# Scores of two heads at a time in a neighbourhood-attention stage

## The chip, the cores and the metric

The kernel runs on one core of a Trainium2 chip. The metric is device time in microseconds (us): 3210.1 us before the change, the median of three runs (3209.25 to 3212.13). The engines are called as in the profile: PE (TensorE, the matmuls; PEld is its weight load), DVE (VectorE), ACT (ScalarE), POOL (GpSimd) and SP (SyncE, which here issues nearly all DMAs).

## The reference

One encoder layer on two sequences, 4096 and 1024 tokens of width 1024. A modulated RMS norm and a projection give queries, keys, values and gates for two groups of heads. Group A has 8 heads of width 64 and does neighbourhood attention on a grid of rows of 64 columns. Group B is a two-way retention of 4 heads of width 128. Both are gated, put side by side, projected and added to the input. The change touches group A's attention alone. Cut to that:

```python
def row_step(args):                      # one row of 64 queries, all heads
    r, q_r = args
    start = jnp.clip(r - kh // 2, 0, rows - kh)          # 8 rows of keys around row r
    k_blk = k_rows[:, :, :, k_idx]                       # 4 column blocks: 16 queries, 32 keys
    s = jnp.einsum('bhnqd,bhrnkd->bhnqrk', q_b, k_blk).astype(jnp.float32)
    s = s + bias[None]                                   # learned 2-D bias, -inf outside the window
    p = jax.nn.softmax(s.reshape(B, H, n_blk, NA_QBLK, kh * NA_KBLK), axis=-1).reshape(s.shape)
    o = jnp.einsum('bhnqrk,bhrnkd->bhnqd', p.astype(v.dtype), v_blk)
```

## The kernel before

The kernel has five stages, each a block in which every engine has a program of its own and waits on semaphores of the others: modulation, the projection for attention, the projection for retention, attention, and the output stage. The change is in the program of PE in the attention stage (`attention_stage`, L1007 on).

The work of that stage is cut like this. A strip is 8 rows of queries (QR) with the 15 rows of keys (KR) around them; there are 10 strips. A unit is one column block of one strip for a group of four heads (GH = 4): 128 queries (8 rows by 16 columns) against 15 rows of 24 or 32 key columns (KCS = 24, 32, 32, 24 for the four blocks), so 360 or 480 keys. A body is two strips (`half` 0 and 1), so UNITS = 8 units and STEPS = 32 heads. There are 5 bodies for each of the two groups of heads, 10 in all, 80 units, 320 heads. The first and the last body stand alone, the others are in hardware loops. A head of a body is called step j (or k); its unit is j // 4.

A head goes through the engines in this order:

1. `score` (PE, L1263): two matmuls, the high and the low part of the queries against the keys, into score bank j % 4. It waits until DVE has used that bank's old scores (head j-4), and at a unit's first head until POOL has placed the unit's queries.
2. `add_bias` (DVE, L1200): adds the bias from the bank into `biased` and takes the row's extreme. It waits for the scores of j, and for ACT to be done with head j-4.
3. `exponentiate` (ACT, L1163).
4. `turn` (PE, L1277): 3 or 4 transposes of the probabilities into PSUM, one for each 8 key columns. It waits for `exponentiate` of j, and for the copy that frees the PSUM bank.
5. `take_out`: copies the transposed probabilities to SBUF, even heads by ACT (L1176), odd heads by DVE (L1211).
6. `value` (PE, L1286): 6 or 8 matmuls (the pairs of passes that the profile shows) of the copied probabilities against the values. It waits for `take_out` of j.
7. `scale_unit` (DVE, L1218): once for each unit, the division by the sums.

The order of each engine is written out by hand. PE (`body`, L1305) runs the scores of the next unit's four heads at each unit's first step, and then, at each step k, `turn(k + 1)` and `value(k)`. The scores of heads 0 to 3 and `turn(0)` stand ahead of the first body. DVE (`body`, L1231) runs, for each head h of unit u, `add_bias(4u + h)`, after an odd h also `take_out(4u + h - 4)`, and after the unit's heads `scale_unit(u - 2)`. ACT (`body`, L1184) runs at each even k `take_out(k - 2)`, and at each k `exponentiate(k)`. In the last body DVE and ACT also prepare the next stage's weights, one instruction in each unit. POOL (`place_q`, L1131) places unit u's queries once all heads of unit u-2 are scored. SP (`load_qk`, L1060) loads the next queries and keys into a half once all heads of that half are scored.

Of the kernel before, what the change touches and what calls it, by code (L numbers as in the profile page):

```python
# [61 lines left out]
GH = 4  # L62
# [3 lines left out]
def at_least(eng, sem, count):  # L66

    if isinstance(count, int) and count <= 0:
        return
    eng.wait_ge(sem, count)  # L70
# [936 lines left out]
def attention_stage(nc, qT_d, kT_d, v_d, tables_d, ident, w_out, na_d):  # L1007
# [4 lines left out]
    with ExitStack() as ctx:  # L1012
# [248 lines left out]
        @block.tensor  # L1261
        def _(pe):
            def score(b, j):  # L1263
                u, h = j // GH, j % GH
                if h == 0:
                    pe.wait_ge(q_placed, 2 * (UNITS * b + u + 1))
                    if u % COLS == 0:
                        pe.wait_ge(k_in[u // COLS], 16 * (b + 1))
                at_least(pe, biased_made, STEPS * b + j - 3)
                keys = k_strip[:, u // COLS, h, :].rearrange("p (r w) -> p r w", w=W)  # L1270
                k0, kc = K0[u % COLS], KCS[u % COLS]
                for part in range(2):
                    last = nc.tensor.matmul(s_banks[j % 4][:, 0:KR * kc], q_block[:, u % 2, part, h, :],  # L1273
                                            keys[:, :, k0:k0 + kc], start=(part == 0), stop=(part == 1))
                last.then_inc(scored, 1)

            def turn(b, j):  # L1277
                pe.wait_ge(exped, STEPS * b + j + 1)

                at_least(pe, turned_act if j % 2 == 0 else turned_dve, STEPS // 2 * b + j // 2)  # L1280
                for c in range(KCS[j // GH % COLS] // 8):
                    last = nc.tensor.transpose(t_banks[j % 2][0:GROUP_KEYS, c, :],  # L1282
                                               probs[:, j % 4, c * GROUP_KEYS:(c + 1) * GROUP_KEYS], ident[:])
                last.then_inc(probs_turned, 1)

            def value(b, j):  # L1286
                u, h = j // GH, j % GH
                pe.wait_ge(turned_act if j % 2 == 0 else turned_dve, STEPS // 2 * b + j // 2 + 1)
                if h == 0:
                    if u % COLS == 0:  # L1290
                        pe.wait_ge(v_in[u // COLS], 16 * (b + 1))
                    at_least(pe, scaled, UNITS * b + u - 1)
                cols = slice(h * NHD, (h + 1) * NHD)
                chunks = KCS[u % COLS] // 8
                for c in range(chunks):
                    last = nc.tensor.matmul(o_banks[u % 2][:, cols], probs_T[0:GROUP_KEYS, j % 2, c, :],  # L1296
                                            v_strip[0:GROUP_KEYS, u // COLS, K0[u % COLS] // 8 + c, cols],
                                            start=(c == 0), stop=(c == chunks - 1))
                last.then_inc(valued, 1)

            for j in range(4):
                score(0, j)
            turn(0, 0)

            def body(b, last):  # L1305
                for k in range(STEPS):
                    if k % GH == 0:
                        for j in range(k + GH, k + 2 * GH):
                            if j < STEPS:
                                score(b, j)  # L1310
                            elif not last:
                                score(b + 1, j - STEPS)
                    if k + 1 < STEPS:
                        turn(b, k + 1)
                    elif not last:
                        turn(b + 1, 0)
                    value(b, k)

            body(0, False)
            with pe.Fori(1, BODIES - 1) as b:  # L1320
                body(b, False)
            body(BODIES - 1, True)


# [358 lines left out]
```

## Time and profile before

| | us |
|---|---|
| median of three runs | 3210.1 |
| the profiled execution | 3207.24 |
| its span | 3205.4 |
| attention stage, first score matmul to last value matmul | 2158.2 to 2656.1 |
| PE busy over the span | 3083.8 (96%) |
| DVE busy | 1482.6 (46%) |
| ACT busy | 842.8 (26%) |

One execution was recorded, and times within it count from the start of its span. "Busy" is the share of a stretch in which an engine has at least one instruction under way; register, branch and wait instructions don't count. On PE the matmuls overlap, each being longer than the distance to the next, so the distance from start to start (the pitch) tells the cost, not the mean duration. The share of an engine over the whole span says little about one stage. The granted clock is PE's, as a share of full speed.

### The profile page before, as it was taken

What the parts mean: (1) busy time and instruction counts of PE and PEld (TensorE: products, weight loads), DVE (VectorE), ACT (ScalarE), POOL (GpSimd) and SP (SyncE); (2) the same over time, 40 slices, a digit from 0 to 9 for tenths busy, and PEclk for the clock granted to TensorE, in tenths of its full rate; (3) what the DMA queues carried; (4) which work ended last, traced back from release to release, by engine and by line L of the source; (5) the groups of instructions that cost most, each with busy time, mean ns of one, the idle gap of its engine ahead of it and who ended that gap; (6) DMA issues with size and microseconds to landing.
All of it is one profiled execution on the core that took longest, in us unless ns stands there. A gap on an engine that the chain in (4) does not pass through costs nothing. (4 is left out here: it accounts for less than half of the span.)

```text
span 3205.4 us, 49077 instructions
## 1 busy us (share of the span) xinstructions
PE 3083.8 (96%) x16672; PEld 2621.1 (82%) x16672; DVE 1482.6 (46%) x3180; ACT 842.8 (26%) x1832; POOL 491.5 (15%) x462
## 2 busy tenths in 40 slices
PE   5899999999999899999999999979999997999999
PEld 1777788888887788888888888869999996888887
DVE  2432443334344433333333333325666675777765
ACT  2222232323233211111111111115555561111110
POOL 0111111111111000000000000002333322333332
PEclk8999999999999999999999999989999998999999
DMA  7368545554555222222222222239789855556663
GB/s 292 122 203 269 162 159 176 170 154 160 180 153 188 98 81 79 79 78 81 81 81 81 81 78 74 78 118 263 209 213 278 232 131 177 201 200 206 205 208 138
DMA packets 232176, 498.33 MB, mean 155 GB/s; under 512 B 27604, under 2 KB 102356, under 8 KB 227670
## 3 DMA queue, kind: packets, MB, share of 16 engines
q1 hardware_dynamic: 230968, 493.46, 48.5%
q0 software_dynamic: 1152, 4.19, 0.4%
q8 instruction: 26, 0.43, 0.1%
q14 instruction: 30, 0.25, 0.0%
HBM read 311.36 MB, written 195.65 MB: 158 GB/s over the span
## 5 line engine op out<-in xcount | busy, mean ns | idle before, releaser
L289 PE MATMUL proj<-w_att_hi,a_h_hi 128*128 128x512 f32 x2560 | 1027.1, 401 | 22.8 <-DVE a_h_lo L391 15.0
L289 PE MATMUL proj<-w_att_hi,a_h_lo 128*128 128x512 f32 x2560 | 1003.1, 392 | 0.0
L289 PE MATMUL proj<-w_att_lo,a_h_hi 128*128 128x512 f32 x2560 | 1001.9, 391 | 0.0
L289 PEld LDWEIGHTS proj<-w_att_hi,a_h_hi 128*128 128x128 f32 x2560 | 484.2, 189 | 116.9 <-issue 15.9
L289 PEld LDWEIGHTS proj<-w_att_hi,a_h_lo 128*128 128x128 f32 x2560 | 483.1, 189 | 104.1
L289 PEld LDWEIGHTS proj<-w_att_lo,a_h_hi 128*128 128x128 f32 x2560 | 484.3, 189 | 92.8
L1296 PE MATMUL o_bank<-v_strip,probs_T 120*128 120x64 f32 x2240 | 288.6, 269 | 4.2 <-DMA v_strip<-v_d 4.2
L1296 PEld LDWEIGHTS o_bank<-v_strip,probs_T 120*128 120x128 f32 x2240 | 277.8, 193 | 5.3 <-issue 4.4
L1139 POOL CAST q_block<-q_strip 128x512 fp32r<-128x512 f32 x80 | 48.9, 611 | 1420.5 <-DMA q_strip<-qT_d 1105.2
L1589 PE MATMUL o_proj<-w_out_hi,o_m_hi 128*128 128x512 f32 x640 | 256.3, 400 | 2.5 <-DVE o_m_lo L1510 2.5
L1589 PE MATMUL o_proj<-w_out_hi,o_m_lo 128*128 128x512 f32 x640 | 252.9, 395 | 0.0
L1589 PE MATMUL o_proj<-w_out_lo,o_m_hi 128*128 128x512 f32 x640 | 252.8, 395 | 0.0
L856 DVE TENSOR_TENSOR weighted<-r_so,within 128x512 f32<-128x512 f32 x40 | 27.7, 692 | 400.4 <-PE r_so L942 400.4
L524 POOL TENSOR_TENSOR qk_stat<-qk_stat,minus_half 128x8 f32<-128x8 f32 x80 | 131.3, 1642 | 506.4 <-DVE qk_stat L585 506.4
L1170 ACT ACTIVATE probs<-biased,neg_max 128x360 f32<-128x360 f32 (+1 forms) x320 | 202.2, 636 | 14.2 <-DVE neg_max L1206 14.2
L1282 PE MATMUL t_bank<-ident,probs 128*120 128x128 f32 x1120 | 176.8, 275 | 0.8 <-ACT probs L1170 0.8
L378 ACT ACTIVATE a_h_full<-a_h_full,a_mod_now 128x128 f32<-128x128 f32 x320 | 127.6, 481 | 167.2 <-POOL a_mod_now L364 163.8
L803 ACT ACTIVATE raw<-proj 128x512 f32<-128x512 f32 x80 | 47.7, 597 | 446.4 <-PE proj L289 446.4
L1273 PE MATMUL s_bank<-k_strip,q_block 128*128 128x360 f32 (+1 forms) x640 | 146.6, 372 | 15.9 <-DMA k_strip<-kT_d 15.9
L1442 ACT ACTIVATE o_m_hi<-o_turn 128x512 fp32r<-128x512 f32 x80 | 43.5, 595 | 427.2 <-PE o_turn L1580 427.2
L545 ACT ACTIVATE qk_squares<-proj 128x512 f32<-128x512 f32 x80 | 47.6, 599 | 384.1 <-PE proj L289 384.1
L1589 PEld LDWEIGHTS o_proj<-w_out_hi,o_m_hi 128*128 128x128 f32 x640 | 121.1, 189 | 29.4 <-DVE o_m_lo L1510 2.9
(131 smaller groups left out, 3696.1 us busy)
## 6 DMA issues: line engine op xcount, KB each, us to landing
k_strip<-kT_d SPq DMA_DIRECT2D x20, 1920.0 KB, 11.7
a_x<-in_x SPq DMA_DIRECT2D x40, 512.0 KB, 5.0
a_xT<-in_xT SPq DMA_DIRECT2D x40, 512.0 KB, 5.5
h_d<-a_h_hi SPq DMA_DIRECT2D x40, 512.0 KB, 2.7
h_d<-a_h_lo SPq DMA_DIRECT2D x40, 512.0 KB, 3.6
kT_d<-k_parts SPq DMA_DIRECT2D x80, 256.0 KB, 4.7
q_strip<-qT_d SPq DMA_DIRECT2D x40, 512.0 KB, 7.1
o_x<-in_x SPq DMA_DIRECT2D x40, 512.0 KB, 3.8
```

The lines of the kernel that those rows point to most:

```text
L289: last = self.nc.tensor.matmul(bank, h[:, par, k, :], w[:, k, cols], start=(k == 0 and j == 0), stop=(k == KB - 1 and j == 2))
L378: last = self.nc.scalar.activation(self.h_full[:, k * P:(k + 1) * P], self.h_full[:, k * P:(k + 1) * P], ACT.Identity, scale=self.mod_now[ ...
L524: nc.gpsimd.tensor_tensor(stat[:, 2, a, :], stat[:, 1, a, :], exps[:, 0:NH], ALU.pow).then_inc(rstd_made, 1)
L545: nc.scalar.activation(squares[:, a, :], banks[a][:], ACT.Square).then_inc(squared, 1)
L803: nc.scalar.activation(raw[:, a], proj[a][:], ACT.Copy, scale=(1.0 if a == 0 else RHD ** -0.5)).then_inc(raw_made, 1)
L1139: nc.gpsimd.tensor_copy(hi, src).then_inc(q_placed, 1)
L1170: nc.scalar.activation(probs[:, j % 4, 0:width].rearrange("p (c r w) -> p c r w", r=KR, w=8), biased[:, j % 4, 0:width].rearrange("p (r c ...
L1273: last = nc.tensor.matmul(s_banks[j % 4][:, 0:KR * kc], q_block[:, u % 2, part, h, :], keys[:, :, k0:k0 + kc], start=(part == 0), stop=(pa ...
L1282: last = nc.tensor.transpose(t_banks[j % 2][0:GROUP_KEYS, c, :], probs[:, j % 4, c * GROUP_KEYS:(c + 1) * GROUP_KEYS], ident[:])
L1296: last = nc.tensor.matmul(o_banks[u % 2][:, cols], probs_T[0:GROUP_KEYS, j % 2, c, :], v_strip[0:GROUP_KEYS, u // COLS, K0[u % COLS] // 8 ...
L1442: last = nc.scalar.activation(m_hi[:, par, 4 * j:4 * j + 4].rearrange("p k t -> p (k t)"), turn_banks[j][:].rearrange("p k t -> p (k t)"), ...
L1589: last = nc.tensor.matmul(banks[2 * par + n][:], m[:, par, k, :], w[:, k, n * 512:(n + 1) * 512], start=(k == 0 and j == 0), stop=(k == KB ...
```

## The change

The scores of the next unit are no longer run for all four heads at a unit's first step, but for two heads at its first step and for the other two at its third. Head j is then scored at step j-4 (even j) or j-5 (odd j). Everything else stays as it is, the programs of the other engines too.

```diff
             def body(b, last):
                 for k in range(STEPS):
-                    if k % GH == 0:
-                        for j in range(k + GH, k + 2 * GH):
+                    if k % 2 == 0:
+                        for j in range(k + GH, k + GH + 2):
                             if j < STEPS:
                                 score(b, j)
                             elif not last:
                                 score(b + 1, j - STEPS)
```

## Rows read from the trace of the kernel before

**Rows 1.** The page's busy time of each engine, share of the span, instructions.

```profile
PE 3083.8 (96%) x16672; PEld 2621.1 (82%) x16672; DVE 1482.6 (46%) x3180; ACT 842.8 (26%) x1832; POOL 491.5 (15%) x462
```

**Rows 2.** Windows: stretch, its us, busy us of each engine, clock, DMA.

```profile
2182.00:2600.00 418.00, 418.00 (x3456) 405.74 (x3455) 269.15 (x829) 248.06 (x690) 133.96 (x147) 1.00 0.84 230
...
2170.00:2175.00 5.00, 4.75 (x24) 4.78 (x25) 0.56 (x1) 1.84 (x5) 0.00 (x0) 0.50 1.06 223
```

**Rows 3.** Timeline of PE: start us, us, instructions merged; attention units in mid-stage.

```profile
2216.95 0.49 PE L1282 MATMUL t_bank<-ident,probs 128*120 128x128 f32 x3
2217.28 0.78 PE L1296 MATMUL o_bank<-v_strip,probs_T 120*128 120x64 f32 x6
2217.89 0.49 PE L1282 MATMUL t_bank<-ident,probs 128*120 128x128 f32 x3
...
2220.18 0.78 PE L1296 MATMUL o_bank<-v_strip,probs_T 120*128 120x64 f32 x6
2220.77 2.02 PE L1273 MATMUL s_bank<-k_strip,q_block 128*128 128x480 f32 x8
2222.63 0.49 PE L1282 MATMUL t_bank<-ident,probs 128*120 128x128 f32 x3
...
2215.56 1.56 PE L1273 MATMUL s_bank<-k_strip,q_block 128*128 128x360 f32 x8
...
2403.00 1.55 PE L1273 MATMUL s_bank<-k_strip,q_block 128*128 128x360 f32 x8
2404.39 0.60 PE L1282 MATMUL t_bank<-ident,probs 128*120 128x128 f32 x4
2404.82 1.00 PE L1296 MATMUL o_bank<-v_strip,probs_T 120*128 120x64 f32 x8
2405.66 0.60 PE L1282 MATMUL t_bank<-ident,probs 128*120 128x128 f32 x4
```

**Rows 4.** Timeline of PE inside two score bursts, from the second matmul on.

```profile
2403.25 0.48 PE L1273 MATMUL s_bank<-k_strip,q_block 128*128 128x360 f32 x2
...
2221.07 0.61 PE L1273 MATMUL s_bank<-k_strip,q_block 128*128 128x480 f32 x2
```

**Rows 5.** Timeline of DVE, and of one weight load, behind three bursts.

```profile
2216.32 0.53 DVE L1206 CUSTOM_DVE_ANT_1 biased<-s_bank,bias_tables 128x360 f32<-128x360 f32 x1 [1.31 <-PE s_bank L1273]
...
2216.77 0.53 DVE L1206 CUSTOM_DVE_ANT_1 biased<-s_bank,bias_tables 128x360 f32<-128x360 f32 x1
...
2217.57 0.56 DVE L1215 COPY probs_T<-t_bank 120x384 f32<-120x384 f32 x1 [0.26 <-PE t_bank L1282]
...
2218.18 0.74 PEld L1296 LDWEIGHTS o_bank<-v_strip,probs_T 120*128 120x128 f32 x6
...
2221.66 0.66 DVE L1206 CUSTOM_DVE_ANT_0 biased<-s_bank,bias_tables 128x480 f32<-128x480 f32 x1 [1.13 <-PE s_bank L1273]
...
2403.72 0.53 DVE L1206 CUSTOM_DVE_ANT_1 biased<-s_bank,bias_tables 128x360 f32<-128x360 f32 x1 [1.38 <-ACT probs L1170]
...
2405.02 0.69 DVE L1215 COPY probs_T<-t_bank 120x512 f32<-120x512 f32 x1 [0.31 <-PE t_bank L1282]
```

**Rows 6.** Timeline of DVE and of one weight load in the last body.

```profile
2609.80 0.65 DVE L1206 CUSTOM_DVE_ANT_0 biased<-s_bank,bias_tables 128x480 f32<-128x480 f32 x1
...
2610.96 0.55 DVE L1215 COPY probs_T<-t_bank 120x384 f32<-120x384 f32 x1
...
2611.57 0.74 PEld L1296 LDWEIGHTS o_bank<-v_strip,probs_T 120*128 120x128 f32 x6 [0.18 <-DVE probs_T L1215]
```

**Rows 7.** Timeline of PE at the start of the stage.

```profile
2162.32 3.40 PE L1273 MATMUL s_bank<-k_strip,q_block 128*128 128x480 f32 x8
...
2170.25 1.51 PE L1296 MATMUL o_bank<-v_strip,probs_T 120*128 120x64 f32 x6 [4.20 <-DMA v_strip<-v_d]
```

**Rows 8.** Timeline of POOL behind the burst that starts at 2403.00.

```profile
2405.51 1.28 POOL L1141 TENSOR_TENSOR q_block<-q_strip,q_block 128x512 fp32r<-128x512 f32 x1 [0.18 <-POOL q_block L1139]
```

**Rows 9.** The page's DMA issues: size, us from issue to landing.

```profile
k_strip<-kT_d SPq DMA_DIRECT2D x20, 1920.0 KB, 11.7
```

## The prediction

> **What bounds the kernel now.** I read the page first: PE is busy 96% of the span and no other engine comes near it [rows 1]. The edit touches only the attention stage (2158 to 2656 us), so the second view is the busy time of each engine inside it. From 2182 to 2600 us PE is busy 418.00 of 418.00 us at a granted clock of 1.00, DVE 269 and ACT 248 [rows 2]. So the order of PE's instructions is the time there: a new order can't gain by filling a hole. It can only change the price of the seams between groups, or open holes. DVE's 64% is an average, and the timeline shows that it is no comfort: DVE works in clumps right after each score burst.
>
> Third view, the timeline of PE, for the pitch (start to start) of each group [rows 3]. I call S a head's two score matmuls, T its transposes, V its value matmuls. In units of 24 key columns a T has 3 matmuls and a V 6, in units of 32 it is 4 and 8. Four heads' S take 2403.00 to 2404.39 = 1.39 us (24 columns) or 2220.77 to 2222.63 = 1.86 (32). T takes 0.33 (2216.95 to 2217.28) or 0.43 (2404.39 to 2404.82), V 0.61 (2217.28 to 2217.89) or 0.84 (2404.82 to 2405.66) ahead of a T, and 0.59 (2220.18 to 2220.77) ahead of an S. The column blocks go 24, 32, 32, 24 and S always works on the next unit, so four kinds of unit repeat, 80 units in all.
>
> **What the edit does to PE's seams.** In place of S S S S T V T V T V T V, PE runs S S T V T V S S T V T V. No instruction is added. There are 80 bursts of eight matmuls now, and all but the one ahead of the loops become two bursts of four. The first matmul of a burst has a longer pitch than the rest: 2403.00 to 2403.25, 0.25 us, against (2404.39-2403.25)/7 = 0.163; with 32 columns 0.30 against 0.223 [rows 3, 4]. Half a burst is then 0.25+3x0.163 = 0.74 us, or 0.30+3x0.223 = 0.97. Two halves cost 0.09 (24) or 0.08 (32) more than one whole. Against that each new seam runs from V into S 0.02 quicker than from V into T, and I put 0.01 on the T that then follows scores. Net +0.055 us, 79 times: **+4.4 us**. Bounds: 79x0.09 = +7.1 if the small gains don't come, 79x(-0.03) = -2.4 if the long first pitch doesn't recur.
>
> The Trainium skill ("TensorE: Matmul & The Clock Gate", Step-by-step: what each phase is for) says that PE pulls a weight load ahead of matmuls in flight, so that the next tile's weights load while this one's matmul runs. By that rule a second entry into the scores costs nothing, and the seams' sum is the -2.4 end in place of +4.4. The trace has 0.25 against 0.163, an entry that is not fully covered.
>
> **What it does to DVE, and what PE then waits for.** DVE's program stays as it is: bias(j-1), bias(j), then the copy (L1215) of odd head j-4 out of PSUM, which V of that head needs. Before, only the first copy of a unit came shortly behind its scores, and two more S gave it time; the two biases ahead of the second copy had scores from that same burst, a T and V pair or more old. After the edit each copy stands behind two biases whose scores PE has only just run. PE issues S(k+4), S(k+5), T(k+1), V(k), T(k+2), and then V(k+1) wants the copy that DVE makes only behind bias(k+4) and bias(k+5).
>
> I count from the start of the score pair. The first bias starts 0.76 behind it with 24 columns (2215.56 to 2216.32) and 0.89 with 32 (2220.77 to 2221.66). Other bursts have less (2403.00 to 2403.72, 0.72), so I take 0.76 and 0.88 [rows 3, 5]. A bias takes 0.455 of DVE with 24 columns (2216.32 to 2216.77) and 0.58 with 32 (2609.80 to 2610.96 is two) [rows 5, 6]. The copy takes 0.56 (T of 3) or 0.69 (T of 4). V's weight load starts 0.05 behind its end (2217.57+0.56 to 2218.18) [rows 5]. PE would start that load 0.11 ahead of V's first matmul, at S+T+V+T-0.11.
> - Next unit 24, this one 24: ready 0.76+0.91+0.56+0.05 = 2.28, wanted 0.74+0.33+0.61+0.33-0.11 = 1.90. So 0.38 late, in both pairs.
> - Next 32, this 24: ready 0.88+1.16+0.56+0.05 = 2.65, wanted 2.13, 0.52 late. In the second pair the last T is already one of four matmuls: 0.42.
> - Next 32, this 32: ready 2.78, wanted 0.97+0.43+0.84+0.43-0.11 = 2.56, 0.22 late, twice.
> - Next 24, this 32: ready 2.41, wanted 2.33, 0.08 late. Second pair, its last T one of three: 0.18.
>
> Together 0.76+0.94+0.44+0.26 = 2.40 us in four units. I take 2.32, since T behind V is up to 0.01 longer than I wrote. The delay is not caught up: behind the late V(k+1) in PE's queue stands the next score pair, and DVE's next bias waits for that pair, so each pair pays again. DVE itself is free by then: behind the copy it has some 0.6 us of scaling, and the next bias is due 0.6+0.76 us or more behind the copy's end.
>
> The trace shows that such lateness reaches PE in full. In the last body DVE has an extra instruction in each unit, its first bias starts late (2609.80), the copy starts back to back behind the second one at 2610.96, and V's weight load waits 0.18 for it [rows 6]. That order and that kind of price I expect in nearly every pair. And there is no slack to use up: elsewhere the load already follows the copy by 0.05 [rows 5].
>
> The first units run at half clock with the same DVE work and won't wait, and the last has no scores: 77.5 units, 19.4 groups of four, x2.32 = **+45.0 us**. Bounds: if the first bias always starts at the shorter 0.72 (and 0.84), 8x0.04x19.4 = 6.2 less; if it starts 0.05 later, 7.8 more; if the copy is never late, 0.
>
> **The start.** V of the first head waits for its DMA until 2170.25, and the scores of unit 1 run in the shadow of that wait, eight in 3.40 us [rows 7]. Four of them now stand behind that V, 0.4 each with the long first pitch on top: **+1.7 us**. At the other end -1.7, if the clock, at half from 2170 to 2175 [rows 2], rises a burst sooner and gives that much back.
>
> **What stays covered.** POOL's next block of queries is released half a unit (about 3 us) later. It is done at 2405.51+1.28, which is 2.4 us behind the burst's end, and the unit that needs it comes two bursts later [rows 8]. K's transfer starts half a unit later too and takes 11.7 us [rows 9] of the four units (24 us) that it has. ACT gains room, since scores now stand between any two even T. If one of these covers were gone, it would be up to 3 us in each of 20 half bodies, 60 us; I count 0. The stages behind only start later.
>
> **Sum.** 45.0+4.4+1.7 = 51.1 us. The profiled execution took 3207.24 us (span 3205.4), 2.9 under the median of 3210.1. That gives 3258 against the profiled one and 3261 against the median; I say 3260.
>
> **Rivals.**
> - *Seams only.* The copy is not late, as DVE's idle third absorbs it. For it: the 64%. Against it: the four sums, and [rows 6]. 4.4+1.7 = +6: 3216.
> - *Not slower.* The long first pitch is the end of V's weight loads and no price of the burst, PE's queue hides it, and DVE is not late either. Then the seams give -2.4 and the start nothing: 3208. It decides once the first pitch of a pair is under 0.20 (24 columns). Against it: 0.25 and 0.30 in the bursts shown [rows 4].
> - *The clock falls.* PE had no holes and now gets one of 0.1 to 0.5 us in each pair. At half clock six V matmuls took 1.51 us against 0.78 [rows 3, 7]. If a tenth of the stage ran so, it would be 50 us on top: 3310. Against it: PE still is busy some 90% of the stage.
>
> The Trainium skill (same page, A second HAM failure mode: psum-queue depth-cycling) describes PE idling briefly between groups often enough that its clock swings between the two levels. No row here shows short waits with a falling clock.
> - *POOL or a transfer comes late after all.* Up to 60 us on top: 3320.
>
> **Chances.** The late copy as worked out 0.80, seams only 0.07, not slower 0.05, clock 0.04, POOL or a transfer 0.04. The forecast's own spread is 3248 to 3272 by its bounds. Below it I add that the pairs with a 32-column unit running may not wait at all, being late by little: 0.70x19.4 = 14 us less. Range 3238 to 3275. A difference under 0.2%, about 6 us, can't be told from none here. Slower by more than that: 0.80+0.04+0.04 and a part of seams only, 0.90; same 0.07; faster 0.03.
>
> **What would show it.** Right: the attention stage grows from 498 to about 548 us; V's weight load waits for DVE's copy (L1215) some 150 times, 0.1 to 0.5 us each, and never for ACT; the copy starts back to back behind the second bias; half bursts of 0.74 and 0.97; clock 1.00 from about 2180 on. Wrong: PE still at 100% in the stage, waits that name ACT, POOL or k_strip, or a clock under 1.00 in mid-stage. The forecast fails as a whole if the copy doesn't stand behind the second bias.

## The result, and the profile after

The changed kernel takes 3255.0 us (median of four runs, 3253.85 to 3255.77) against 3209.7 before (median of four). The ratio is 1.014, 95% interval [1.0122, 1.0157]: 45 us slower. The forecast was 3260, range 3238 to 3275. The profiled execution took 3254.88 us, its span is 3253.1.

The time is in the attention stage. Its first score matmul starts at 2159.07 (before 2158.24) and its last value matmul ends at 2702.70 (before 2656.14): 543.6 us against 497.9, 45.7 more. The windows of the changed kernel, in the columns of [rows 2], show that PE no longer is busy all the time, and that the clock is at full all the same:

```profile
2182.00:2640.00 458.00, 448.82 (x3447) 409.18 (x3446) 263.31 (x828) 247.30 (x689) 133.66 (x146) 1.00 0.76 210
```

The view of waits (who waited for whom, us in total, times, longest) over the whole stage says for what; it lists waits from 0.15 us on. Before, the first of these two lines had 0.7 us in 4 times, and the second wasn't there. The second is no time of its own: the first matmul waits while its weight load does, so the two lines overlap and don't add up. No wait of PE for ACT's copies, for POOL or for the transfer of the keys has come in.

```profile
PEld o_bank L1296 <- DVE probs_T L1215: 34.4, 104, 0.8
...
PE o_bank L1296 <- DVE probs_T L1215: 5.5, 21, 0.6
```

One pair of the changed kernel, next unit 32 columns, this one 24, first PE and PEld, then DVE. They answer to [rows 3 to 6]:

```profile
2224.54 1.14 PE L1273 MATMUL s_bank<-k_strip,q_block 128*128 128x480 f32 x4
2225.51 0.49 PE L1282 MATMUL t_bank<-ident,probs 128*120 128x128 f32 x3
2225.84 0.78 PE L1296 MATMUL o_bank<-v_strip,probs_T 120*128 120x64 f32 x6
2226.45 0.49 PE L1282 MATMUL t_bank<-ident,probs 128*120 128x128 f32 x3
...
2227.20 0.74 PEld L1296 LDWEIGHTS o_bank<-v_strip,probs_T 120*128 120x128 f32 x6 [0.49 <-DVE probs_T L1215]
...
2227.89 1.14 PE L1273 MATMUL s_bank<-k_strip,q_block 128*128 128x480 f32 x4
...
2225.43 0.66 DVE L1206 CUSTOM_DVE_ANT_0 biased<-s_bank,bias_tables 128x480 f32<-128x480 f32 x1 [1.09 <-ACT probs L1170]
...
2226.01 0.65 DVE L1206 CUSTOM_DVE_ANT_0 biased<-s_bank,bias_tables 128x480 f32<-128x480 f32 x1
...
2226.59 0.55 DVE L1215 COPY probs_T<-t_bank 120x384 f32<-120x384 f32 x1
...
2228.78 0.66 DVE L1206 CUSTOM_DVE_ANT_0 biased<-s_bank,bias_tables 128x480 f32<-128x480 f32 x1 [1.64 <-PE s_bank L1273]
```

Read it as a loop. The pair's scores start at 2224.54, and the transposes follow 0.97 later (2225.51). The first bias starts 0.89 behind the scores' start, the second 0.58 later, and the copy starts another 0.58 later, back to back (2226.59), and ends at 2227.14. V's weight load starts at 2227.20, having stood idle for 0.49. Then come V and, at 2227.89, the next pair, for which DVE sits idle 1.64 us. So both engines have holes in the same 3.35 us: each waits for the other in turn. DVE is busy only 57% of mid-stage (263.31 of 458), and still its two biases and its copy are part of the path in every pair. (The view puts the first bias down to ACT. But the `exponentiate` that it waits for, that of the head four back, had ended 3.6 us earlier; the scores came last.)

The same column pattern repeats every four units. From that pair to its like it is 26.72 us; before, from 2220.77 to the line of 2244.96 below, it was 24.19. That is 2.53 more. Outside DVE's hardware loops it is less: 26.35 us, 2.16 more. (DVE has more bodies outside its loops than PE: the first and the last of each of the two groups of heads, four of ten.) The first line here is of the kernel before, the others are of the changed one:

```profile
2244.96 0.47 PE L1273 MATMUL s_bank<-k_strip,q_block 128*128 128x480 f32 x1
...
2251.26 0.47 PE L1273 MATMUL s_bank<-k_strip,q_block 128*128 128x480 f32 x1
...
2384.75 1.14 PE L1273 MATMUL s_bank<-k_strip,q_block 128*128 128x480 f32 x4
...
2388.06 1.14 PE L1273 MATMUL s_bank<-k_strip,q_block 128*128 128x480 f32 x4
...
2411.10 1.14 PE L1273 MATMUL s_bank<-k_strip,q_block 128*128 128x480 f32 x4
...
2385.60 0.66 DVE L1206 CUSTOM_DVE_ANT_0 biased<-s_bank,bias_tables 128x480 f32<-128x480 f32 x1 [1.05 <-PE s_bank L1273]
```

The last line is why: outside the loops the first bias starts 0.85 behind the scores (2384.75 to 2385.60), inside them 0.89, and the pairs are 3.31 us long against 3.35. In the loops DVE waits against a register in place of a constant, and `wait_apart` puts a `sem_inc` between the wait and the bias. Which of the two costs the 0.04 was not tried; both stand on the path here. The same difference stands in the trace before (0.84 and 0.88 behind bursts of 32 columns, medians), where it cost nothing.

### The profile page after: what moved, and what is told of

The parts are those of the page before. It is cut to its first block and busy times, and to the rows that moved or that the text cites. A ratio compares the mean times of both kernels' runs of the same rounds, so it can differ in the third digit from the quotient of the medians.

```text
span 3253.1 us, 49077 instructions
## 1 busy us (share of the span) xinstructions
PE 3120.3 (96%) x16672; PEld 2627.6 (81%) x16672; DVE 1477.4 (45%) x3180; ACT 843.2 (26%) x1832; POOL 491.4 (15%) x462
## 5 line engine op out<-in xcount | busy, mean ns | idle before, releaser
L289 PE MATMUL proj<-w_att_hi,a_h_hi 128*128 128x512 f32 x2560 | 1028.9, 402 | 18.9 <-DVE a_h_lo L391 11.0
L1296 PE MATMUL o_bank<-v_strip,probs_T 120*128 120x64 f32 x2240 | 301.6, 275 | 16.7 <-DMA v_strip<-v_d 5.5
L1296 PEld LDWEIGHTS o_bank<-v_strip,probs_T 120*128 120x128 f32 x2240 | 276.0, 192 | 45.0 <-DVE probs_T L1215 34.4
L1273 PE MATMUL s_bank<-k_strip,q_block 128*128 128x360 f32 (+1 forms) x640 | 165.9, 382 | 15.8 <-DMA k_strip<-kT_d 15.8
L1442 ACT ACTIVATE o_m_hi<-o_turn 128x512 fp32r<-128x512 f32 x80 | 43.4, 595 | 428.3 <-PE o_turn L1580 428.3
L1206 DVE CUSTOM_DVE_ANT_0 biased<-s_bank,bias_tables 128x480 f32<-128x480 f32 x160 | 98.9, 655 | 116.6 <-PE s_bank L1273 100.2
L1180 ACT ACTIVATE probs_T<-t_bank 120x384 f32<-120x384 f32 (+1 forms) x160 | 87.0, 544 | 243.9 <-PE t_bank L1282 243.9
```

The costliest lines, as they stand in the source:

```text
L289: last = self.nc.tensor.matmul(bank, h[:, par, k, :], w[:, k, cols], start=(k == 0 and j == 0), stop=(k == KB - 1 and j == 2))
L1180: nc.scalar.activation(probs_T[0:GROUP_KEYS, 0, 0:chunks].rearrange("p c q -> p (c q)"), t_banks[0][0:GROUP_KEYS, 0:chunks].rearrange("p c ...
L1206: nc.vector.tensor_tensor_reduce(out=rows(biased[:, j % 4, 0:KR * KCS[n]]), in0=rows(s_banks[j % 4][:, 0:KR * KCS[n]]), in1=bias, scale=1. ...
```

## The experiments

Each was timed together with the kernel before, on the same chip. I name them by what they do.

**The copy between the biases.** The theory was the late copy plus seams, the rivals that small pieces starve the engines, or DVE's load as such. This edit of DVE on top of the change takes the copy out of its place behind two fresh biases and changes no amount of work:

```diff
-                        if h % 2 == 1 and not (first and u == 0):
-                            take_out(b, GH * u + h - GH)
+                        if h % 2 == 0 and not (first and u == 0):
+                            take_out(b, GH * u + h - GH + 1)
```

> The changed kernel with one more edit: DVE makes the copy of the odd head between the two biases of a pair, not behind them. PE's order is that of the changed kernel, its bursts of two heads stay. My theory (PE waits for DVE's copy because it stands behind two fresh biases, the seams cost a little): the copy is ready at 0.88+0.58+0.56+0.05 = 2.07 at the latest against 2.13 wanted (32 columns next, 24 now), so the waits of V's weight load for the copy fall from 40 us to under 2, and what is left of the change is its seams and its start: 3209.7+4.4-1 = 3213, 3211 to 3216. Rival A (PE loses the time because it is fed in smaller pieces, whoever feeds it): nothing but the order of two DVE instructions changes, so 3250 or more. Rival B (DVE has too much to do in the stage): its work is unchanged, so the time too, 3255.

Measured: 3214.8 us (3212.68 to 3217.24), ratio 1.0014 [1.0005, 1.0023]. 40 of the 45 us are gone. From 2182 to 2600 us PE is busy all the time again. V's weight load waits 0.15 us or more for the copy only five times, 1.8 us in all and all in the last body. The copy (2204.81) now stands between two biases with its transposes just done:

```profile
2182.00:2600.00 418.00, 418.00 (x3420) 402.74 (x3418) 270.57 (x819) 245.92 (x685) 132.67 (x145) 1.00 0.81 231
```

```profile
2203.20 1.14 PE L1273 MATMUL s_bank<-k_strip,q_block 128*128 128x480 f32 x4
2204.17 0.60 PE L1282 MATMUL t_bank<-ident,probs 128*120 128x128 f32 x4
...
2204.03 0.66 DVE L1206 CUSTOM_DVE_ANT_0 biased<-s_bank,bias_tables 128x480 f32<-128x480 f32 x1 [0.60 <-PE s_bank L1273]
...
2204.81 0.69 DVE L1215 COPY probs_T<-t_bank 120x512 f32<-120x512 f32 x1
2205.41 0.65 DVE L1206 CUSTOM_DVE_ANT_0 biased<-s_bank,bias_tables 128x480 f32<-128x480 f32 x1
```

Both rivals fall. What is left is 4.5 us by the medians (1.6 to 7.4 by the interval). In the trace, four units in mid-stage take 24.45 us against 24.22 before (means from unit 16 to unit 72), 0.056 for each of the four new seams, so 4.5 for all 79. The stage as a whole is 6.3 us longer in the profiled executions (504.2 against 497.9); what goes beyond the seams is in the last body, where those five waits are.

**The same edit on the kernel before**, as a control.

> The kernel before with the same DVE edit alone (copy of the odd head between the biases, scores of four heads in one burst). My theory: PE waits for that copy only four times there, 0.7 us in all, so the time stays within 1 us of 3209.7. A rival by which the DVE order is worth something in itself would show it here as 5 us or more in either direction.

Measured: 3210.9 us, ratio 1.0001 [0.9992, 1.001]. The order of DVE is worth nothing by itself; it is worth 40 us where the scores come in pairs.

**One head at a time.** On top of the copy between the biases, `if True: for j in range(k + GH, k + GH + 1)` in PE's body.

> As the run with the copy between the biases, but PE runs the scores of one head at each step: 319 bursts of two matmuls in place of 159 of four. This prices the seams alone, if no wait comes in. My theory: 160 more seams at 0.055 us = 8.8 us on top of the run with pairs, so 3222, and no waits for DVE's copy. Rival (the long first matmul of a burst is a matter of its length or of a wait, and does not recur): no difference from the pairs. Rival (smaller pieces starve DVE and ACT): waits of PE for ACT's probabilities or DVE's copies, and well over 3230.

Measured: 3231.9 us, ratio 1.0066 [1.0052, 1.008]: 17 us over the pairs, where 8.8 were expected. The expectation missed, and the trace divides the sum. In mid-stage PE is busy 417.98 of 418.00 us and four units take 24.88 us in place of the pairs' 24.45. (From the start of unit 16's first V to that of unit 72 it is 348.3 and 342.3 us; a fourteenth of each.) That is 0.43 for eight more seams, 0.054 each, as priced. What goes beyond the seams comes in the last body: from unit 72 to the stage's end it takes 56.2 us against 48.3. The last experiment is on it. The profiled execution is the fastest of the five (3227.2), 4.7 us under their median, and that part of the 17 is in no trace.

The last body also shows the clock falling. PE waits 1.21 us for a copy (to 2621.64), and at 2623.8 the granted clock goes to half for 3.4 us (timeline of PE, then the windows of [rows 2]):

```profile
2621.64 0.88 PE L1296 MATMUL o_bank<-v_strip,probs_T 120*128 120x64 f32 x6 [1.21 <-DVE probs_T L1215]
...
2623.78 1.14 PE L1273 MATMUL s_bank<-k_strip,q_block 128*128 128x480 f32 x2
...
2619.00:2623.70 4.70, 3.49 (x28) 3.01 (x27) 3.69 (x7) 3.01 (x8) 0.45 (x1) 1.00 1.06 409
2623.70:2627.20 3.50, 3.50 (x16) 3.23 (x16) 2.71 (x8) 1.62 (x5) 1.84 (x2) 0.51 0.95 213
```

From 2623.78 to 2627.46 PE does what takes some 2.1 us at full clock, so this fall made about 1.6 us. That the wait brought it about is not shown: in the last run below PE waits 1.26 us at the same place, and the clock stays at full.

**More work for DVE ahead of the copy**, in the changed kernel.

```diff
+        spare = sb("spare", [P, 256])
...
                         if h % 2 == 1 and not (first and u == 0):
+                            nc.vector.memset(spare[:], 0.0)
                             take_out(b, GH * u + h - GH)
```

> The changed kernel with one more DVE instruction ahead of each copy of an odd head: a memset of 128x256 elements of a spare tile, some 0.25 us (d, to be read from the profile; DVE has the time, it is idle for a third of the stage). My theory says that DVE's clump (two biases, copy) is the path in nearly every pair: each of some 155 pairs grows by d in full, the two column kinds alike: with d = 0.25 it is 39 us on top, 3294. Rival (the waits come from an average load or from PE's seams and DVE has slack elsewhere in the pair): under a third of that.

Measured: 3289.4 us, 34.4 over the changed kernel, ratio to before 1.0246 [1.0231, 1.0262].

```profile
2228.12 0.66 DVE L1207 CUSTOM_DVE_ANT_0 biased<-s_bank,bias_tables 128x480 f32<-128x480 f32 x1 [1.11 <-PE s_bank L1275]
...
2228.70 0.65 DVE L1207 CUSTOM_DVE_ANT_0 biased<-s_bank,bias_tables 128x480 f32<-128x480 f32 x1
...
2229.37 0.27 DVE L1239 MEMSET spare<- 128x256 f32 x1
2229.56 0.49 DVE L1216 COPY probs_T<-t_bank 120x384 f32<-120x384 f32 x1
```

From the second bias to the copy it is now 0.86 us (2228.70 to 2229.56), before 0.58, and the copy itself is 0.06 shorter (0.49 against 0.55). So d is 0.28-0.06 = 0.22 us. Times 155 pairs that is 34 us, and the stage grew by 33.7: every pair paid in full.

**The same memset in the kernel before.** Each memset here also waits on a semaphore for the one before, which the version in the changed kernel doesn't do.

> The kernel before (scores of four heads in one burst) with the same extra DVE memset of 128x256 ahead of each copy of an odd head, as a control of the run that had it in the changed kernel (0.27 us each there, and 34 us on the whole). Here a wait on the memset before stands ahead of each memset. The scores for the biases ahead of the copy are mostly old, and DVE is idle 0.2 to 1.0 us ahead of each copy, waiting for T. My theory: the memset fits in that idle time for most copies; it costs at most 0.1 us where the idle time was only 0.19 to 0.25, some 80 copies: 0 to 8 us. Rival (DVE's load in the stage as such decides): the same +34 us.

Measured: 3210.2 us against 3208.9, ratio 1.0003 [0.9994, 1.0012]. DVE does 34 us more work in mid-stage (303.38 us busy against 269.15 in [rows 2]) and PE doesn't notice:

```profile
2182.00:2600.00 418.00, 418.00 (x3455) 405.73 (x3454) 303.38 (x964) 248.05 (x690) 133.67 (x146) 1.00 0.84 230
```

DVE is busy 73% there and costs nothing; in the changed kernel it is busy 57%, and the order of its work costs 40 us. The position of the work decides here, not its amount.

**Pairs in the first body only**, fours in the others, the copy between the biases.

```diff
-            body(0, False)
+            body(0, False, 2)
```

The third argument is how many heads' scores a burst has; the other bodies have 4.

> PE runs the scores of two heads at a time in the first body only and of four heads in the others, and DVE makes the copy of the odd head between the two biases throughout. It prices the start: the V that waits for its DMA now comes ahead of half of unit 1's scores. By the changed kernel's trace the second unit's first V came 1.4 us sooner than before, with the clock at full 3 us sooner; seven more seams cost 0.4. Theory: 1.0 us under the kernel before, 3209.2, with the whole gain ahead of unit 2. Rival (the start in the changed kernel was a draw of when the clock rose): within 0.5 us of before or above it.

Measured: 3208.65 us against 3208.92, ratio 0.9997 [0.9988, 1.0006]. The clock was back at full 3.6 us sooner than before, counted from the stage's first score matmul (17.3 us against 20.8; in the changed kernel 17.7). But only 0.2 us of that is left from unit 8 on. The 1.4 us of my expectation were read at the second unit's first V, and there the pairs have two heads' scores fewer behind them, 0.9 us of work that comes later. By the times the run can't be told apart from the kernel before.

**One head at a time, but pairs in the last body.**

> As the run with the scores of one head at each step, which took 3231.9, 9 us more than its seams account for, but with pairs in the last body. There DVE has one more instruction of 1.2 us in each unit (the weights of the next stage), and PE waited up to 1.4 us for a copy in each unit. Theory: those waits come only with one head at a time and go, so 3231.9-9 = 3223, and the seams (0.11 us in each unit) stay. Rival (the seams cost more than I read): no change, 3232.

Measured: 3226.2 us, ratio 1.0049 [1.0034, 1.0064], 5.6 less than with one head throughout, where 9 were expected. The waits for the copy in the last body fall from 6.7 to 2.8 us on PEld. Half of what is left is one wait of 1.5 us at that body's start, where POOL still follows scores of single heads. And of the 5.6 some 1.6 may be the fall of the clock, which the profiled execution of this run doesn't have. Here is what made the waits, in the last body of the run with one head throughout:

```profile
2633.91 1.28 POOL L1141 TENSOR_TENSOR q_block<-q_strip,q_block 128x512 fp32r<-128x512 f32 x1 [0.18 <-POOL q_block L1139]
...
2634.23 2.04 DVE L239 TENSOR_TENSOR w_out_lo<-w_out_raw,w_out_hi 128x1024 fp32r<-128x1024 f32 x1
...
2636.19 0.52 DVE L1206 CUSTOM_DVE_ANT_1 biased<-s_bank,bias_tables 128x360 f32<-128x360 f32 x1
...
2636.65 0.68 DVE L1215 COPY probs_T<-t_bank 120x512 f32<-120x512 f32 x1
...
2637.38 0.97 PEld L1296 LDWEIGHTS o_bank<-v_strip,probs_T 120*128 120x128 f32 x8 [0.91 <-DVE probs_T L1215]
```

The weights' subtraction on DVE takes 2.04 us where it took 1.22 before, because POOL's own subtraction, released later by the later scores, is under way when it starts. It holds bias and copy up, and PE waits 0.91 for the copy.

## Why the prediction was right

**The late copy**, forecast 45.0 us, the largest term, came out at some 42. Place and order are as worked out, and so is the price in the loops. The four kinds of pair came out at 3.35, 3.70, 3.33 and 2.97 us from start to start in the loops (medians; the rows show 3.35, 2224.54 to 2227.89). With the working's times at which the copy is ready, 0.11 from weight load to matmul, and V's 0.59 or 0.81 ahead of scores (the 0.81 from the trace before, where the working has 0.82), the sums are 2.65+0.11+0.59 = 3.35, 2.78+0.11+0.81 = 3.70, 2.41+0.11+0.81 = 3.33 and 2.28+0.11+0.59 = 2.98. Four units grew by 2.53, forecast 2.32+0.22 = 2.54. Removing the late place took 40 of 45 us away, and the memset shows that the loop passes a delay on one for one.

What was off is where the first bias starts. I took the larger value for the whole stage, and the smaller as a bound. The smaller belongs to DVE's four of ten bodies outside the loops: 12 groups of four units at 2.53 and 7.4 at 2.16 make 46.3 us with the seams, where 19.4 at 2.54 made 49.3. Less 4.3 for the seams, that is 42 us for the term. With the start below the whole is 45.8, and the stage measured 45.7.

**The seams**, forecast 4.4 us: the trace of the pairs with the copy out of the way gives 0.056 a seam, that of single heads 0.054. The times alone would not have shown it, with 1.6 to 7.4 us. The first matmul's long pitch recurs, so the rival "not slower" fails on its own mark: the first pitch of a pair with 24 columns is 0.25 again (median), and the halves take 0.97 (2224.54 to 2225.51) with 32 columns, the forecast figure.

**The start**, forecast +1.7, has the wrong sign: it is about -0.5, an estimate from the run with pairs in the first body only (0.2 us under the kernel before from unit 8 on, seven seams of 0.055 included). Half of unit 1's scores do stand behind the late V:

```profile
2171.27 1.51 PE L1296 MATMUL o_bank<-v_strip,probs_T 120*128 120x64 f32 x6 [5.51 <-DMA v_strip<-v_d]
...
2174.36 1.95 PE L1273 MATMUL s_bank<-k_strip,q_block 128*128 128x480 f32 x4
2176.10 0.80 PE L1282 MATMUL t_bank<-ident,probs 128*120 128x128 f32 x3
2176.74 0.78 PE L1296 MATMUL o_bank<-v_strip,probs_T 120*128 120x64 f32 x6
...
2178.39 1.14 PE L1273 MATMUL s_bank<-k_strip,q_block 128*128 128x480 f32 x4
```

But the clock rose behind them: six V matmuls take 1.51 us at 2171.27 and 0.78 at 2176.74. Unit 2's scores are reached 19.3 us behind the stage's start (18.9 before), and they run at full clock, where before most of that burst was at half (2.7 us from 2177.18 for eight against 1.86). In all six profiled runs whose first body has the scores in pairs or singly, the clock rose to full, to stay there through mid-stage, 17.2 to 19.8 us behind the first score matmul, and in the three with fours 20.2 to 23.2 us. So scores behind the late V went with an earlier rise in all nine, though the two groups lie only 0.4 us apart; what the clock reacts to is not shown. The -0.5 lies inside the term's bounds.

**What was costed at nothing** held: POOL, the transfers and ACT caused PE no wait beyond those at the stage's start, which were there before. The clock stayed at 1.00 from 2182 to 2640 with PE idle 9.2 us in 68 holes of at most 0.25 us, so the third rival did not come. In the changed kernel with the memset it stayed at 1.00 too, with 29.2 us in 116 holes of up to 0.79 us. The Trainium skill ("TensorE: Matmul & The Clock Gate", A second HAM failure mode: psum-queue depth-cycling) tells of a kernel in which PE's brief idling between groups makes the clock swing; these two traces don't show it. The one fall seen after the start is that in the last body with single heads.

**The waits themselves.** The groups view from 2182 us to the stage's end has 39.0 us of idle time ahead of V's weight loads, and names DVE's copy for 34.4 of it:

```profile
L1296 PEld LDWEIGHTS o_bank<-v_strip,probs_T 120*128 120x128 f32 x2201 | 269.9, 191 | 39.0 <-DVE probs_T L1215 34.4
```

The 34.4 are the waits of 0.15 us and more. By the trace's single records 148 loads waited, where I put some 150, and each of them starts 0.05 us behind the end of DVE's copy. A transpose's weight load lasts 0.14 us at a pitch of 0.11, so each wait shows as 0.03 less than the delay it stands for (0.49 in the pair above, worked out as 0.52 late). 39.0+148x0.03 = 43.4 us of delay, 13 of the waits being in the last body with its extra work for DVE.

**The sum.** The three terms came out at about 42, 4.4 and -0.5, 46 us together, where the sum had 51.1; two were too high and none was too low, so no error covered another. The forecast's own spread, 3248 to 3272, is not what its bounds add up to: all at their low end give 3244, all at their high end 3271.

## What to carry to other kernels

Where two engines feed each other in a fixed order, add up the loop between them: the time from a burst's start to its consumer's last instruction, against what the producer has to do meanwhile. Splitting a burst can take away the work that the producer has as cover, and a consumer that is busy 57% can then be part of the bound; moving one of its instructions to where its input is already there gave back 40 of 45 us. Each entry into a burst of scores and back has a price of its own, here 0.054 us net, and most of it could be read in the trace before, off the first pitch of a burst.

## What the runs showed of the hardware that I had not expected

DVE's subtraction of two 128x1024 tiles in SBUF (L239) takes 1.22 us alone, and 2.04 to 2.18 us where POOL's subtraction (L1141, 1.28 us) had started 0.2 to 0.3 us before it (seven times): at 2634.23, POOL ends at 2635.19, and 0.96+1.08 = 2.04. In all 23 cases of these runs in which POOL ends 0.2 us or more behind DVE's start, DVE ends 1.08 to 1.09 us behind POOL's end; six of them are in the last body of the changed kernel, where DVE takes 1.30 to 1.58. So all but 0.14 us of DVE's work came after POOL was through. The Trainium skill says that a DVE instruction with two inputs in SBUF contends with a POOL instruction that reads SBUF, and that such contention is an exclusive lock ("SBUF — State Buffer", Who interferes with whom); this trace agrees, apart from the 0.14. It turned up because later scores moved POOL's work onto DVE's; in the kernel before the two never overlap in the last body.

After a loop body's wait (against a register, with a `sem_inc` behind it) the DVE instruction starts 0.04 us later than after the wait of a body outside the loops, 0.89 against 0.85 us from the scores' start. Hidden before, it made 0.37 us in four units here (2.53 against 2.16).
